# Moving the key sum, the variance sum and their ScalarE steps within the levels of a triangular inverse

### Which function is being tuned?

```python
def rwkv7_scan(r, w, k, v, a_vec, b_vec):
    def step(S, inp):
        r_t, w_t, k_t, v_t, a_t, b_t = inp
        sa = jnp.einsum('bhvk,bhk->bhv', S, a_t)
        S = S * w_t[:, :, None, :] + sa[..., None] * b_t[:, :, None, :] + v_t[..., None] * k_t[:, :, None, :]
        y = jnp.einsum('bhvk,bhk->bhv', S, r_t)
        return S, y
...
def rwkv7_time_mix(...):
    ...
    kk = heads(k * k_k)
    kk = kk / jnp.maximum(jnp.sqrt(jnp.sum(kk * kk, axis=-1, keepdims=True)), 1e-12)
    ...
    y = rwkv7_scan(rh, heads(decay), kh, vh, -kk, kk * ah)
    mean = jnp.mean(y, axis=-1, keepdims=True)
    var = jnp.mean(jnp.square(y - mean), axis=-1, keepdims=True)
    yn = ((y - mean) * lax.rsqrt(var + RW_GN_EPS)).reshape(B, T, D)
    ...
```

### What does the change do?

The order of the lists of TensorE, ScalarE and VectorE within the levels of the inverse is altered; no operation is added or removed. On TensorE the two halves of the level-1 `inverses` now stand together with `key_sum` behind them, and `variance` comes behind the level-2 `corrections`. On ScalarE the logarithm of the key sum, that of the variance and the key's exponential are now placed between the halves of `keep_correction`, one step later each. On VectorE `unit_key` moves behind the first half of the level-3 `grow`.

```diff
@@ TensorE
                         corrections(m, 1, h)
                         if prior:
                             step(m - 1, 14 + h)
-                    inverses(m, 1, 0)
+                    for h in (0, 1):
+                        inverses(m, 1, h)
                     if following:
                         pe.wait_ge(g.w_ready.sem, g.w_ready.base + 2 * m + 2)
                         key_sum(m + 1)
-                    inverses(m, 1, 1)
+                    for h in (0, 1):
+                        corrections(m, 2, h)
                     if prior:
                         variance(m - 1)
-                    for h in (0, 1):
-                        corrections(m, 2, h)
                     for h in (0, 1):
                         inverses(m, 2, h)
                     for h in (0, 1):
@@ ScalarE
                         growth(m + 1)
                     if prior:
                         squares(m - 1)
+                    keep_correction(m, 2, 0)
                     if following:
                         log_key(m + 1)
+                    keep_correction(m, 2, 1)
                     if prior:
                         log_variance(m - 1)
-                    keep_correction(m, 2, 0)
-                    keep_correction(m, 2, 1)
+                    keep_correction(m, 3, 0)
                     if following:
                         inverse_key(m + 1)
-                    keep_correction(m, 3, 0)
                     keep_correction(m, 3, 1)
                     if following:
                         blend(m + 1)
@@ VectorE
                     grow(m, 1, 1)
                     grow(m, 2, 0)
                     grow(m, 2, 1)
+                    grow(m, 3, 0)
                     if following:
                         unit_key(m + 1)
-                    grow(m, 3, 0)
                     grow(m, 3, 1)
```

### Where does the old version spend its time?

One profiled execution on the slowest core, in us unless ns is written; L12 is line 12 of the kernel. 1 busy time (PEld: TensorE's weight loads), 2 busy tenths in 40 slices (PEclk: granted clock), 3 DMA queues, 4 the chain that ended last, 5 costly groups with the idle time before them and its releaser, 6 DMA issues. The chain is left out here.

```text
span 3708.8 us, 61623 instructions
## 1 busy us (share of the span) xinstructions
PE 3523.4 (95%) x25217; PEld 2773.9 (75%) x25217; DVE 1993.1 (54%) x2415; ACT 1227.0 (33%) x1623; POOL 1585.4 (43%) x1150
## 2 busy tenths in 40 slices
PE   8998999999999889998898979999999999999899
PEld 6876778888888567777777857888888877774667
DVE  6886555554234652216667536555542446858452
ACT  4553333332112562225464523333311122232321
POOL 3432387773332133334433313877733332570242
PEclk9999999999999999999999989999999999999999
DMA  2111022224211142231212021222243112211211
GB/s 99 45 54 36 29 88 82 80 84 142 101 51 47 45 149 91 91 120 58 77 49 82 26 80 40 91 85 79 74 142 105 54 40 92 75 52 40 91 45 74
DMA packets 74496, 276.67 MB, mean 75 GB/s; under 512 B 8257, under 2 KB 8641, under 8 KB 73793
## 3 DMA queue, kind: packets, MB, share of 16 engines
q1 hardware_dynamic: 68544, 252.89, 19.6%
q10 hardware_dynamic: 5760, 20.97, 1.4%
HBM read 208.82 MB, written 65.01 MB: 74 GB/s over the span
## 5 line engine op out<-in xcount | busy, mean ns | idle before, releaser
L117 POOL TENSOR_TENSOR gap<-ones 128x1 f32<-128x1 f32 x152 | 42.2, 278 | 1339.5 <-PE ps L150 870.6
L120 POOL TENSOR_TENSOR wlo<-wraw,whi 128x1024 fp32r<-128x1024 f32 (+3 forms) x152 | 397.8, 2617 | 12.7
L150 PE MATMUL ps<-xh,whi 128*128 128x512 f32 x832 | 268.8, 404 | 31.8 <-DVE xl L1862 9.7
L150 PE MATMUL ps<-xl,whi 128*128 128x512 f32 x832 | 263.1, 398 | 0.0
L150 PE MATMUL ps<-xh,wlo 128*128 128x512 f32 x832 | 262.8, 397 | 0.0
L870 DVE TENSOR_TENSOR h<-ps,h 128x1024 f32<-128x1024 f32 (+1 forms) x56 | 68.5, 1224 | 313.7 <-PE ps L399 275.0
L150 PEld LDWEIGHTS ps<-xh,whi 128*128 128x128 f32 x832 | 154.9, 190 | 83.3 <-DVE xl L1862 12.2
L984 POOL TENSOR_TENSOR wlo<-wraw,whi 128x512 fp32r<-128x512 f32 x126 | 167.4, 1343 | 62.2 <-ACT whi L1107 62.2
L150 PEld LDWEIGHTS ps<-xl,whi 128*128 128x128 f32 x832 | 158.1, 190 | 38.0
L150 PEld LDWEIGHTS ps<-xh,wlo 128*128 128x128 f32 x832 | 157.4, 189 | 37.9
L118 POOL TENSOR_SCALAR whi<-wraw 128x1024 fp32r<-128x1024 f32 (+3 forms) x152 | 180.1, 1185 | 0.0
(11 more groups left out here) (622 smaller groups left out, 9403.0 us busy)
## 6 DMA issues: line engine op xcount, KB each, us to landing
wraw<-w_ffn_in SPq DMA_DIRECT2D x88, 512.0 KB, 3.5
ffn_hidden<-sum_of_squares SPq DMA_DIRECT2D x44, 512.0 KB, 2.6
rw_next<-rw_kept SPq DMA_DIRECT2D x40, 512.0 KB, 5.2
wraw<-w_ffn_out SPq DMA_DIRECT2D x32, 512.0 KB, 3.7
ffn_stage<-ffn_hidden SPq DMA_DIRECT2D x30, 512.0 KB, 5.3
rw_kept<-rw_stage SPq DMA_DIRECT2D x24, 512.0 KB, 2.6
rw_kept<-rw_stage ACTq DMA_DIRECT2D x24, 512.0 KB, 2.7
wraw<-w_ple SPq DMA_DIRECT2D x16, 640.0 KB, 3.8
```

The lines of the kernel that those rows point to most:

```text
L117: nc.gpsimd.tensor_tensor(g.gap[:, 0:1], g.ones[:, 0:1], g.ones[:, 0:1], ALU.mult)
L120: nc.gpsimd.tensor_tensor(g.wlo[:, s, 0:w], g.wraw[:, s, 0:w], g.whi[:, s, 0:w].bitcast(F32), ALU.subtract).then_inc(g.w_split.sem, 1)
L150: last = nc.tensor.matmul(acc[:, hf, :], w[:, s, c:c + P], x[:, kt, hf * HALF:(hf + 1) * HALF], start=start and kt == 0 and n == 0, stop=s ...
```

### How fast was the old version?

| | |
|---|---|
| time, median of 3 | 3713.33 us (3710.54 to 3718.88) |
| the profiled execution | 3710.54 us, span 3708.8 us |
| TensorE busy in the span | 3523.4 us (95%) |
| VectorE, ScalarE, GpSimd busy | 1993.1, 1227.0, 1585.4 us |
| mean granted TensorE clock | 0.976 |
| one 62 us stretch of the core (1926 to 1988 us) | TensorE 56.87, VectorE 43.13, ScalarE 35.07, GpSimd 24.91 us busy; clock 0.94 |

### What happened to the run time?

Change in run time: +0.85%.

The changed kernel takes 3746.36 us (median of 4 runs, 3745.13 to 3750.6) against 3716.11 us of the kernel before (median of 4, 3710.54 to 3718.93): a ratio of 1.0085, 95% interval 1.0069 to 1.0099. It is 30 us slower.

The account below looks back on a forecast made before the run. It took TensorE as the bound where the inverse is built, busy 4.11 of 4.18 us. Six middle passes at 2.55 us (15.3 us) and about 4.5 us in the first made about 20 us: 3733 us, range 3722 to 3746.

Parts of the forecast that it names:

- The wait at level 3: Second half of the level-3 inverse: TensorE waits about 2.0 us for copies behind the key's table load and exponential.
- The wait at level 1: Second half of the level-1 inverse: it follows the first directly, so TensorE stands some 0.55 us for ScalarE's copies.
- The logarithm between the halves of level 2: Level-2 copies on ScalarE: the logarithm's load and 1.09 us are mostly covered by the variance sums moved there too.
- The first pass: First of the eight passes: about 4.5 us lost, as it has no variance sums to cover the logarithm.
- Nothing in the last pass: Last of the eight passes: no loss expected.
- No slack to absorb it: Behind the inverse, down to the next pass: everything hangs on the finished inverse, so no slack absorbs the waits.
- The sum of the waits: All passes: 2.55 us in each of six middle ones, about 4.5 us in the first, together about 20 us.
- The clock: Granted clock, already at 0.50 behind the inverse stretch: it may fall earlier, worth some us either way.

### Why was the prediction right in direction and cause, and too low?

It forecast 3733 us, 20 us slower, within 3722 to 3746 us; the median was 3746.36 us, 30 us slower, just outside. The main cause of the loss is the place of the key's inverse square root on ScalarE. A table load of 1.28 us and an exponential of 1.01 us now stand between the copies for the two halves of level 3 on which TensorE waits. With this move alone (and the key's scaling on VectorE, which follows it) the kernel took 3740.68 us in place of 3713.05, 27.6 us more, where the whole change costs 30.

- **The wait at level 3, said to be 2.0 us in each of seven passes: right.** With the exponential moved alone, TensorE waited 1.9 us seven times, 13.6 us in all. In the changed kernel it waited 1.8 us there in five of the seven passes of the profiled execution. In a sixth the wait shows as 0.22 us, since the matmuls ahead of it ran at half clock and took up the time; the second half still starts when the last copy ends (1962.30 and 1962.35 us).
- **The wait at level 1, said to be 0.55 us: right.** It is 0.49 us in each of the six middle passes. With the key's steps on ScalarE and VectorE put back and TensorE's new order left, the kernel took 3721.51 us, 0.18% over before (0.03 to 0.33%): the new order of TensorE is the small part.
- **The logarithm between the halves of level 2, said to be mostly covered by the variance sums: right.** TensorE waited 0.20 us there in each of the six middle passes.
- **The first pass, said to lose 4.5 us for want of the variance sums: right for the waits, too low in all.** TensorE's timeline of the changed kernel has there (L2053 is the key's sum, L2136 the level-2 inverse, L2127 the level-3 corrections):

```profile
1693.07 3.29 PE L2053 MATMUL ps<-rw_next,rw_masks 128*128 128x512 f32 x4
...
1698.35 1.12 PE L2136 MATMUL ps<-rw_inverse 64*64 64x32 f32 x32
1701.50 1.12 PE L2136 MATMUL ps<-rw_inverse 64*64 64x32 f32 x32 [2.04 <-ACT rw_inverse L2315]
1702.46 3.54 PE L2127 MATMUL ps<-rw_inverse,rw_levels 64*64 64x32 f32 x64
```

  The key's logarithm makes a wait of 2.04 us. The key's sum ahead of it took 3.29 us and the corrections behind it 3.54, in place of 1.95 and 2.25 before, as the granted clock fell to 0.50 twice in this pass, at 1692.3 and at 1702.6 us. The inverse stretch of this pass, from the squaring of the key to the second copy of the solutions, grew from 23.5 to 31.1 us (7.6), and to 27.8 us (4.3) with TensorE's waits filled with small matmuls that nobody reads.
- **Nothing in the last pass: right**, 43.1 us before and 43.0 after.
- **No slack to absorb it: right.** The inverse stretches of the seven passes together grew by 30.1 us (171.9 to 202.0), of the 37.8 us by which the two profiled executions differ.
- **The sum of the waits, said to be about 20 us: right.** The kernel with its waits filled shows it apart from the clock, which stayed at 1.00 up to the last level. From the first inverse of level 1 (L2136) to the last corrections (L2143, there L2147), the kernel before, in the first pass and in a middle one whose first inverse starts at 1929.51 us:

```profile
1690.94 1.12 PE L2136 MATMUL ps<-rw_inverse 64*64 64x32 f32 x32
...
1703.54 0.69 PE L2143 MATMUL ps<-rw_inverse,rw_levels 32*32 32x32 f32 x32
...
1943.85 0.69 PE L2143 MATMUL ps<-rw_inverse,rw_levels 32*32 32x32 f32 x32
```

  The same with the waits filled:

```profile
1692.93 1.12 PE L2136 MATMUL ps<-rw_inverse 64*64 64x32 f32 x32
...
1710.08 0.69 PE L2147 MATMUL ps<-rw_inverse,rw_levels 32*32 32x32 f32 x32
...
1947.02 1.07 PE L2136 MATMUL ps<-rw_inverse 64*64 64x32 f32 x32
...
1964.02 0.69 PE L2147 MATMUL ps<-rw_inverse,rw_levels 32*32 32x32 f32 x32
```

  That is 4.55 us more in the first pass (12.60 to 17.15), forecast 4.5, and 2.66 in each of the six middle ones (14.34 to 17.00), forecast 2.55: 20.5 us in all.
- **The clock, counted as some microseconds either way and so as nothing in the sum: this step failed.** It went one way. The waits set in ahead of the fall that came in the last level anyway, so the half clock (granted clock 0.50) began as early as level 3, in the first pass as early as level 1, and TensorE stood at it for 122.5 us of the eight passes (103 in a second execution) in place of 55. With matmuls that nobody reads put into the waits, which shortened none of them, the half clock came back from 103 to 56.5 us and the time from 3745.92 to 3733.2 us on one chip: the clock was worth 12.7 us (0.34%). With it held, 15.6 us over before were left in the time there, and 22.3 us in the earlier run on another chip (3735.32 over 3713.05); in the inverse stretches 20.6 to 21.7 us were left, which is about the sum that the prediction had made from the waits.

The Trainium skill, TensorE: Matmul & The Clock Gate, "Terms", puts the penalty of a throttled clock at the throttled time times the share of pulses withheld. By that the 46.5 us of half clock that filling took away (103 less 56.5) would be 23 us, an estimate. The two profiled executions from which the half clock was read differ by 7.6 us, the medians by 12.7 us, and the measurement decides. The timeline gives one reason: where ScalarE's copy is awaited, a slow matmul only uses up the wait, as the first half of the level-3 inverse did (1.97 us in place of 1.07, with 0.22 us of wait behind it).

What stays open: in single executions the two stretches outside the inverse varied by up to 10 us together between kernels, with half clock coming and going at a pass's start, so where the part of the 12.7 us beyond the 7.1 to 9.5 us of the inverse stretches lies is not settled by these traces. Which of the filled waits held the clock was not tried, nor the logarithm's move or the key's scaling by itself. The two parts of the change measured alone, 27.6 and 8.5 us, add up to more than the whole, so no exact share of the 30 us can be given to either.

### What carries over to other kernels?

Work put between the two halves of a chain is free only if the other engine has enough of its own between the same halves: 2.3 us of ScalarE ahead of a copy that had 1.1 us of matmul to hide behind cost 1.9 us seven times, while behind the same work one place earlier, ahead of both halves, the next copy still waited 0.18 us for TensorE. When a change opens waits on TensorE, price the clock as well as the wait, on the side of slower, above all where the trace already shows the clock falling a little later in the same stage: here it added 12.7 us to the 15.6 that were left with the waits filled. A small idle time in the record ahead of a matmul doesn't clear the wait, if the matmuls before it have become longer: the same wait showed as 0.22 us in one pass and as 1.8 in five others.

### What did the runs show of the hardware?

With small bf16 matmuls in its waits (24 in a middle pass, the longest run of them 16 in 1.92 us) TensorE's granted clock stayed at 1.00 through levels 1 to 3 in all seven passes of both executions; with those waits idle it fell to 0.50 ahead of the last level in all seven, in both executions. Filling the waits with work that nobody reads made the changed kernel 0.34% faster.

A change of table cost ScalarE little more than the load: the copy ended at 1959.23 us, the load ran from 1959.25 for 1.28 us, and the exponential began at 1960.54. The Trainium skill, ScalarE: Activation LUTs, "What ACT_TABLE_LOAD costs", gives about 1283 ns for the load and as much again, about 1380 ns, for a drain; the trace agrees on the load (1283 ns in all seven of this function), but shows no such drain between copy and exponential here: 1.31 us passed from the end of the copy to the start of the exponential, and the measurement decides.
